# Queries and keys of two attention heads, projected with wide matmuls over both parts of x and added on VectorE

## The edit

The four slabs sq, sk, fq and fk leave the form with 48 matmuls of 256 columns (`project` with `feature_major`) and take the wide one (`gate_slab`) with 16 matmuls of 512 columns and 16 of 256. Each then fills two PSUM banks, whose halves VectorE adds into SBUF (`gate_sum`). ScalarE no longer copies sq and sk out of PSUM; the squares of fq and fk, and their normalised copies, read the sums in SBUF; the squares stand behind the work of the stick-breaking heads in ScalarE's order. The functions that are now called for these slabs stand in the kernel before:

```diff
--- before.py
+++ after.py
@@ -53,6 +53,7 @@
 VALUE_PAIRS = [("mv0", "mv1"), ("gv0", "gv1")]
 ROPED = ["mq0", "mk0", "mq1", "mk1"]
 IN2 = ["v", "sv", "sq", "sk", "fq", "fk", "fv", "cc", "cx", "cb", "u"]
+WIDE2 = ["sq", "sk", "fq", "fk"]
 OUT1 = ["o0", "o2", "o3", "o1"]
 EARLY = [f"e{n}_{m}" for n in range(2) for m in range(4)]
 FFN_ORDER = (["g0", "v0"] + [n for f in range(1, FF - 2) for n in (f"g{f}", f"v{f}", f"d{f - 1}")]
@@ -297,9 +298,9 @@
         ffn_tenants("ffn1")
         for q in range(6):
             tenant(f"n2_{q}", (4, 5, 6, 7, 2, 3)[q], 2 if q < 4 else 4)
-        for n, b in (("v", 0), ("sv", 1), ("sq", 2), ("sk", 3), ("fq", 6), ("fk", 7), ("fv0", 0), ("fv1", 4), ("cc", 1), ("cx", 0),
-                     ("cb", 1), ("u", 0)):
-            tenant(n, b, 2 if n in ("fq", "fk") else 1)
+        for n, b in (("v", 0), ("sv", 1), ("sq_0", 2), ("sq_1", 3), ("sk_0", 6), ("sk_1", 7), ("fq_0", 0), ("fq_1", 1),
+                     ("fk_0", 6), ("fk_1", 7), ("fv0", 0), ("fv1", 4), ("cc", 1), ("cx", 0), ("cb", 1), ("u", 0)):
+            tenant(n, b)
         tenant("f", 4)
         for hh in range(4):
             tenant(f"ss{hh}", 2 + hh % 2)
@@ -388,7 +389,7 @@
                 return proj_used[stage], int(name[1:]) + 1
             if stage == "mix2" and name[0] == "m":
                 return full(f"br{name[1:]}_3")
-            if name in EARLY or stage == "mix2":
+            if name in EARLY + WIDE2 or stage == "mix2":
                 return full(f"{name}_1")
             if name == "fv":
                 return full("fv1")
@@ -449,6 +450,7 @@
         sqT, skT = piece(7168, 2, T), piece(7680, 2, T)
         sv = piece(8192, TT, 256)
 
+        wide_sums = dict(zip(WIDE2, (sqT, skT, piece(6656, 2, T), piece(12288, 2, T))))
         fqp, fkp = piece(5632, FOX_H, T), piece(9216, FOX_H, T)
         fv = piece(10240, TT, 256)
         fz = piece(10752, T)
@@ -1009,10 +1011,12 @@
 
             def fox_square(j):
 
-                act.wait_ge(*full(("fq", "fk")[j]))
-                src = bank(("fq", "fk")[j])
-                act.activation(fsq[j], src.rearrange("p (a b) -> p a b", a=2), ACT.Square)
-                act.activation(small_half(smh, j), src, ACT.Square).then_inc(s("f_sq"), 1)
+                name = ("fq", "fk")[j]
+                for c in range(2):
+                    act.wait_ge(*given_back(f"{name}_{c}"))
+                act.activation(fsq[j], wide_sums[name], ACT.Square)
+                act.activation(small_half(smh, j), wide_sums[name].rearrange("p a b -> p (a b)"), ACT.Square)\
+                   .then_inc(s("f_sq"), 1)
 
             def fox_norms():
 
@@ -1048,16 +1052,16 @@
 
             tables("natural_log_exp_and_others")
             for k in range(19):
-                if k < 11 and IN2[k] in ("sq", "sk", "sv", "cc", "cb", "u", "v"):
-                    evacuate(IN2[k], {"sq": sqT, "sk": skT, "sv": sv, "cc": cc, "cb": cbT, "u": uT, "v": vt}[IN2[k]])
+                if k < 11 and IN2[k] in ("sv", "cc", "cb", "u", "v"):
+                    evacuate(IN2[k], {"sv": sv, "cc": cc, "cb": cbT, "u": uT, "v": vt}[IN2[k]])
                 if k == 6:
                     forget_values_out()
-                if k in (4, 5):
-                    fox_square(k - 4)
                 if 4 <= k <= 7:
                     stick_a(k - 4)
                 if 5 <= k <= 8:
                     stick_b(k - 5)
+                if k in (4, 5):
+                    fox_square(k - 4)
                 rnd(b2 + k + 3)
                 if k == 8:
                     fox_norms()
@@ -1663,8 +1667,8 @@
                 name, dst = ("fq", "fk")[j], (fqp, fkp)[j]
                 for par in range(2):
                     r = slice(64 * par, 64 * par + 64)
-                    dve.scalar_tensor_tensor(out=dst[r, par::2, :], in0=two(name)[r], scalar=V(name + "g")[r],
-                                             in1=frs[j][r], op0=ALU.mult, op1=ALU.mult).then_inc(*frees(name))
+                    dve.scalar_tensor_tensor(out=dst[r, par::2, :], in0=wide_sums[name][r], scalar=V(name + "g")[r],
+                                             in1=frs[j][r], op0=ALU.mult, op1=ALU.mult).then_inc(s("fox_normed"), 1)
 
             def forget_sums():
 
@@ -1742,6 +1746,9 @@
                             layer_norm()
                 if 4 <= k <= 7:
                     stick_scores(k - 4)
+                if k < 11 and IN2[k] in WIDE2:
+                    for c in range(2):
+                        gate_sum(IN2[k], c, wide_sums[IN2[k]][:, c, :])
                 if 5 <= k <= 8:
                     stick_arg(k - 5)
                 if k == 8:
@@ -2397,7 +2404,8 @@
                 pair = [(bank(f"ss{i}"), slice(64 * (i % 2), 64 * (i % 2) + 64)) for i in (2 * p, 2 * p + 1)]
                 for i in (2 * p, 2 * p + 1):
                     take_bank(pe, f"ss{i}")
-                pe.wait_ge(*given_back("sk"))
+                for c in range(2):
+                    pe.wait_ge(*given_back(f"sk_{c}"))
                 for o, r in pair:
                     pe.matmul(o[:, 0:T], skT[r, p, 0:P], sqT[r, p, :], start=True, stop=True)
                 for i, (o, r) in enumerate(pair):
@@ -2423,7 +2431,7 @@
             def fox_scores(i):
                 name = f"fs{i}"
                 take_bank(pe, name)
-                pe.wait_ge(*given_back("fk"))
+                pe.wait_ge(s("fox_normed"), 4)
                 pe.wait_ge(s("forget_made"), 1)
                 o = bank(name)
                 pe.matmul(o[:, 0:P], fqp[:, i, 0:P], fkp[:, i, 0:P], start=True, stop=True)
@@ -2474,7 +2482,7 @@
                     value_tile("v", 1, ("second",)).then_inc(*fills("v"))
                 elif k == 1:
                     value_tile("sv", 1, ("both", "second")).then_inc(*fills("sv"))
-                elif name in EARLY:
+                elif name in EARLY + WIDE2:
                     gate_slab("in2", name)
                 elif name == "fv":
                     forget_values()
```

## The computation

```python
proj = xn @ w_in                       # (256, 1024) @ (1024, 6916)
(cb, cc, cx, uv, sb_q, sb_k, sb_v, fx_q, fx_k, fx_v, f_raw, gate_raw) = jnp.split(proj, idx, axis=-1)
y_a = _short_conv_mixer(cb, cc, cx, w_conv)
y_b = _spatial_gating_mixer(uv, w_s, b_s, ln_g, ln_b)
y_c = stick_breaking(sb_q, sb_k, sb_v)                 # 4 heads of 64
fq, fk = _rms_norm(heads(fx_q), q_norm_g), _rms_norm(heads(fx_k), k_norm_g)
log_f = jax.nn.log_sigmoid(f_raw + b_f)
y_d = forgetting(fq, fk, fx_v, lax.cumsum(log_f))      # 4 heads of 64
...
```

## The kernel as it stood

| what | value |
|---|---|
| time, median of 3 (lowest to highest) | 717.41 us (717.33 to 717.63) |
| the profiled execution: its own time / span | 717.75 us / 716.0 us |
| PE (TensorE matmul) busy | 710.1 us, 99% of the span |
| PEld (TensorE weight load, overlaps PE) busy | 629.5 us, 88% |
| DVE (VectorE) busy | 562.1 us, 78% |
| ACT (ScalarE) busy | 375.0 us, 52% |
| the chain of work that ended last | PE 97%, ACT 1%, DVE 1%, DMA 1% |
| granted TensorE clock | 1.00 |

### Profiler output for the unedited kernel

The page is one execution under the profiler, slowest core; times in us unless marked ns, Lnnn a source line. Parts: engine busy times, 40 slices in busy tenths (PEclk is TensorE's granted clock), DMA queues, the critical chain, the costliest instruction groups (busy, mean ns, idle before and its releaser), DMA issues.

```text
span 716.0 us, 11319 instructions
## 1 busy us (share of the span) xinstructions
PE 710.1 (99%) x4380; PEld 629.5 (88%) x4380; DVE 562.1 (78%) x678; ACT 375.0 (52%) x463; POOL 53.6 (7%) x62
## 2 busy tenths in 40 slices
PE   9999999999999999999999999999999999999998
PEld 8998887888888888999998888998988888888887
DVE  5979868899998889987668877987788666566674
ACT  6545476765555455565575454544456433443341
POOL 1446000001110000021000000000000000000000
PEclk9999999999999999999999999999999999999999
DMA  8865324356455455447344445455526655555431
GB/s 341 315 195 186 125 111 172 118 189 228 176 200 211 176 185 204 145 146 257 126 173 145 154 173 177 149 198 184 214 80 243 227 177 180 193 208 181 177 119 59
DMA packets 19753, 129.18 MB, mean 180 GB/s; under 512 B 2304, under 2 KB 2816, under 8 KB 5120
## 3 DMA queue, kind: packets, MB, share of 16 engines
q1 hardware_dynamic: 19568, 128.51, 49.9%
q10 hardware_dynamic: 144, 0.10, 0.1%
HBM read 126.50 MB, written 1.05 MB: 178 GB/s over the span
## 4 chain that ended last, share of the span: by engine, by line
PE 97%; ACT 1%; DVE 1%; DMA 1%; issue 1%
PE ps L1936 21%; PE ps L1911 14%; PE ps L1912 13%; PE ps L1913 13%; PE ps L1944 11%; PE ps L1956 8%; PE ps L1961 4%; PE ps L2157 1%; PE ps L2180 1%; PE ps L1883 1%; DMA h<-in_x 1%; PE ps L2187 1%; PE ps L1981 1%; PE ps L1997 1%; PE ps L1868 1%; PE ps L1988 1%
## 5 line engine op out<-in xcount | busy, mean ns | idle before, releaser
L666 ACT ACTIVATE hiw<-raw 128x2048 fp32r<-128x2048 f32 x115 | 220.0, 1915 | 200.6 <-PE ps L1944 99.7
L1145 DVE TENSOR_TENSOR low<-raw,hiw 128x2048 fp32r<-128x2048 f32 x115 | 267.6, 2330 | 60.2 <-ACT hiw L666 59.7
L1936 PE MATMUL ps<-xx,hiw 128*128 128x512 f32 x656 | 156.2, 390 | 0.0
L1936 PEld LDWEIGHTS ps<-xx,hiw 128*128 128x128 f32 x656 | 121.5, 188 | 24.4
L1944 PEld LDWEIGHTS ps<-xx,low 128*128 128x128 f32 x656 | 83.9, 191 | 3.0
L1944 PE MATMUL ps<-xx,low 128*128 128x256 f32 x656 | 85.2, 283 | 0.0
L1911 PE MATMUL ps<-hiw,yhi 128*128 128x512 f32 (+1 forms) x210 | 82.1, 391 | 0.0
L1912 PE MATMUL ps<-low,yhi 128*128 128x512 f32 (+1 forms) x210 | 81.5, 388 | 0.0
L1913 PE MATMUL ps<-hiw,ylo 128*128 128x512 f32 (+1 forms) x210 | 81.3, 387 | 0.0
L1911 PE MATMUL ps<-xx,hiw 128*128 128x256 f32 x240 | 68.8, 287 | 0.0
L1486 DVE TENSOR_REDUCE arena<-ps 128x512 f32<-128x1024 f32 x41 | 50.1, 1222 | 23.3 <-PE ps L1944 23.2
(11 more groups left out here) (291 smaller groups left out, 961.2 us busy)
## 6 DMA issues: line engine op xcount, KB each, us to landing
raw<-in_slabs SPq DMA_DIRECT2D x116, 1024.0 KB, 4.8
vec<-in_vec SPq DMA_DIRECT2D x1, 1258.5 KB, 7.6
cst<-in_cst SPq DMA_DIRECT2D x1, 1220.0 KB, 14.0
h<-in_x SPq DMA_DIRECT2D x2, 512.0 KB, 4.5
raw<-in_slabs SPq DMA_DIRECT2D x2, 512.0 KB, 6.6
arena<-arena SPq DMA_DIRECT2D x16, 64.0 KB, 4.8
out<-h SPq DMA_DIRECT2D x1, 512.0 KB, 2.7
out<-h SPq DMA_DIRECT2D x1, 256.0 KB, 2.1
```

The lines of the kernel that those rows point to most:

```text
L666: act.activation(hiw[:, n % SPLIT, :], raw[:, n % RAW, :], ACT.Copy).then_inc(hi_made, 1)
L1145: dve.tensor_tensor(low[:, n % SPLIT, :], raw[:, n % RAW, :], hiw[:, n % SPLIT, :].bitcast(F32), ALU.subtract).then_inc(lo_made, 1)
L1936: pe.matmul(banks[:, c, :], hi[:, kt, cc_], xx[:, kt].rearrange("p a b -> p (a b)"), start=kt == 0, stop=False)
```

## Timing with the edit

New time over old: 1.003, so close to no change.

The changed kernel takes 720.22 us (median of 8, 718.34 to 720.53) against 717.54 us for the kernel before beside it (717.33 to 717.89): ratio 1.003, 95% interval 1.0021 to 1.0039. It is slower by 0.3%.

A forecast was written before the change was run, and what follows sets the result against it. The prediction took TensorE to bound the stage, with its one wait lengthened by forget gates about 1.9 us later: 717.4 + 1.9 = 719.3 us. It predicted 719.2 us, with 8 chances in 10 between 717.2 and 720.4.

The forecast's parts named there:

- TensorE bounds the stage and the wide form saves little, 0.4 us for four slabs: TensorE's gapless matmuls: same 12,288 columns streamed, 5.76 against 5.66 us, about 0.10 us saved a slab.
- VectorE's and ScalarE's turns set the forget gates, and the squares and sums of fq and fk lengthen the turns: From step 4 on each engine idles only until the other is done, so longer turns delay the forget gates.
- the two sums of fk at 1.4 us in step 5: VectorE's sums of fk (1.4 us), with fk's squares behind them, enter the same turn in step 5.
- 0.8 us in step 4, 2.2 us by the end of step 5, 1.9 us at the gates: Delay of the turns: squares of fq in step 4, sums and squares of fk in step 5, then the forget gates.
- where the prediction allowed 0.3 us: Behind step 5, where VectorE waits for TensorE: about 0.3 us of the delay is absorbed.
- TensorE waits 4 us in place of 1.7: At the cumulated forget gates: TensorE arrives 0.4 us earlier, gates come 1.9 us later, wait about 4 us.
- Nothing behind gives the time back: Behind the wait for the gates: TensorE is busy 99% of the span, so the delay stays.
- 719.2 us: Predicted time of the changed kernel; slower by over 0.2% had 0.65.
- The likeliest case: The predicted time of 719.2 us, from forget gates about 1.9 us later.
- The forecast mechanism: Sums and squares of fq and fk lengthen the turns, so TensorE waits longer for gates about 1.9 us late.
- the range: Time of the changed kernel between 717.2 and 720.4 us, with 8 chances in 10.

The follow-up runs named there:

- sq and sk alone: The changed kernel with only sq and sk in the wide form, fq and fk as before: 717.11 us, ratio 0.9996 against the kernel before.

## Looking back

### Why the prediction was right in direction and missed half of the cause

The main cause of the slower time is one wait of TensorE, ahead of the first forgetting scores at about 386 us. The change made the cumulated forget gates, on which TensorE waits there, 0.91 us later and the wait 2.17 us long in place of 1.70, because ScalarE now squares fq and fk ahead of the next high part, 1.04 us each time. That makes the span 0.9 us longer. In five executions of eight the granted TensorE clock was below 1.0 on average, and they took 720.2 to 720.5 us where the others took 718.3 to 718.8 us. Where such a fall was profiled, in two other kernels with a wait of 2.63 and 3.77 us at this place, the clock was halved right behind it and 16 wide matmuls took 5.4 to 5.6 us in place of 4.0. With the gates in the changed kernel moved ahead of the low part of the slab of their step, so that the wait is gone, it took 716.12 us and its clock never fell. With the gates made 0.9 us late in the kernel before, and nothing else, that took 719.66 us, again in two groups (718.4 to 718.6 us at a clock of 1.0, 719.6 to 720.1 us below it).

- *TensorE bounds the stage and the wide form saves little, 0.4 us for four slabs.* Right in kind, too small in size. The saving was priced from a gate slab that follows small matmuls (5.66 us). A wide slab behind another slab takes 5.57 us against 5.76 us, so TensorE was 0.7 us ahead by step 7, counted from the start of sq. It lost that again in its waits. What reached the end is that it handed over the first stick-breaking scores 0.58 us earlier, so that the turns of VectorE and ScalarE began earlier.
- *VectorE's and ScalarE's turns set the forget gates, and the squares and sums of fq and fk lengthen the turns.* Right as a chain; of the two it is the squares. The prediction counted the two sums of fk at 1.4 us in step 5. They ran while VectorE would otherwise have waited for ScalarE, and at most 0.12 us of the sums of fq and fk is seen in the turns, while the squares take 1.04 us in step 4 and 1.04 us in step 5. Put behind the copy of the next high part, the squares left a kernel of 716.79 us against 717.75 us before (ratio 0.9988, interval 0.9979 to 0.9997), with all eight sums still on VectorE.
- *0.8 us in step 4, 2.2 us by the end of step 5, 1.9 us at the gates.* Counted from the first stick-breaking score the turns grew by 1.03, 2.20 and 1.63 us. The sum comes out near that by luck, since it put the sums in the place of the squares; the 0.8 us for step 4 was an estimate with no row behind it, and 0.57 us were absorbed later where the prediction allowed 0.3 us. The term that the sum left out is TensorE's 0.58 us at the first scores. With it, and 0.14 us by which the profiled execution was ahead at the start of sq, the delays in the trace are 0.31, 1.48 and 0.91 us.
- *TensorE waits 4 us in place of 1.7.* It waits 1.27 + 2.17 = 3.44 us, in two places. The first wait, for a PSUM bank that ScalarE empties behind its high part, was not foreseen. With it taken away the later wait grew to 3.77 us and the time was 720.17 us, so no part of the loss is seen to come from it.
- *Nothing behind gives the time back.* Right: the span grew by 0.9 us, as the gates did.
- *719.2 us.* The likeliest case fell in neither group of executions. The forecast mechanism makes 718.3 to 718.8 us; the half clock, which no sentence of the prediction named, makes the rest up to 720.2 to 720.5 us. That 720.22 us lies within the range, and near 719.2 us, is luck: a delay of the gates twice too large stands in for a fall of the clock that was not foreseen.

The profiled execution of the changed kernel itself ran at full clock, so the fall is not seen in its own trace, and how long the wait was in the five executions below 1.0 was not recorded. That the fall belongs to this wait is shown by the kernel before with late gates and by the changed kernel with the bank freed earlier (16 matmuls in 5.60 and 5.41 us behind the wait), and by its absence in every kernel with a wait of 1.70 us or less there.

### What to carry to other kernels

When an engine at 99% has a single wait, ask first what the change does to that wait: work taken from TensorE ahead of it was worth only what it let the awaited work begin earlier (0.58 us here), and half a microsecond more of waiting went with 2.7 us more of time. Work of an engine that takes turns with another should stand behind what the other engine waits for: with the squares of fq and of fk each behind the copy of the high part of their step, a loss of 0.3% became a gain of 0.1%. And look at all the times with their clocks, not at one profile: where the times form two groups, a profile shows an execution of only one of them.

### What the runs showed of the hardware that was not expected

A wait of a few microseconds in an otherwise dense stream of matmuls can bring the granted clock down to 1.2 GHz after the matmuls have begun again, in two of the three kernels below in part of the executions only:

| kernel | wait ahead of the scores, profiled execution | executions below a clock of 1.0 | median |
|---|---|---|---|
| changed, gates first | none | 0 of 11 | 716.12 us |
| changed, squares behind | 1.6 us | 0 of 11 | 716.79 us |
| sq and sk alone | 1.70 us | 0 of 11 | 717.11 us |
| before | 1.70 us | 0 of 25 and 0 of 15 | 717.45, 717.75 us |
| changed | 2.17 us | 5 of 8 | 720.22 us |
| before, gates late | 2.63 us | 6 of 9 | 719.66 us |
| changed, bank freed earlier | 3.77 us | 5 of 5 | 720.17 us |

The wait of the executions that were not profiled is not known. In the profiled fall of the kernel with late gates the 16 wide matmuls took 5.60 us where they take 4.00 us at full clock, 1.6 us more; between the medians of the two groups lie 1.3 us in that kernel and 1.6 us in the changed one. The page "TensorE: Matmul & The Clock Gate" of the Trainium skill, in Part 1 on the clock gate, describes two clock states and says that the gate does not start its watch with the kernel, so that the point of a change varies from run to run. On the two states the traces agree: with late gates the stretch of 388 to 391 us was granted 0.50 and the stretch of 384 to 387 us 1.00. That the changed kernel fell in five executions of eight, and not in the other three, would fit the second statement; no run here shows that this is the reason.
